# mLSTM by chunks of 128 tokens with carried states, in place of scores against all keys

## The diff under test

Keys are no longer scored against every query. For each head, the keys of each block are transposed and scaled by their gates (`turn_keys`, `scale_keys`), multiplied with the block's values and a column of ones (`deltas`), and added to a state of 128 by 129 that goes from block to block, forward and backward (`states`): 6 transposes and 10 products per head. A unit then scores its queries against its own block's 128 keys only, weights them for both directions, multiplies the weights with the values (129 columns, one product for each direction), and adds the query times the entering states (258 columns) scaled by a gate. The division by the denominator comes after, and the result of 128 by 128 is transposed once. The weights come out of the scores with the keys on partitions, so they are not transposed. The 128 by 128 triangle of each direction is masked once per layer, so GpSimd has no work per unit. The stage before writes the values with a one beside them, transposes 36 instead of 24 gate rows, and stores the running maxima in DRAM. The scores, the deltas and the turned keys each have one buffer in PSUM.

```diff
+            new = token_parts(m, 12 + i, tokens(m, 6), i * GC, by_act)
+            for t, p in enumerate(new):
+                p.store = lambda act, x, t=t, i=i: act.activation(
+                    value_pair(m, t, i).rearrange("p (e c) -> p e c", e=2)[:, :, 0:P], x.rearrange("p (e c) -> p e c", e=2),
+                    ACT.Copy, scale=UNSCALE)
+            parts += new
...
         def gate_columns(pe, bank):
             n = 0
-            for r in (M, log_f):
+            for r in (M, G, log_f):
                 for di in range(2):
-                    for t in range(6):
+                    for t in FORWARD if di == 0 else range(6):
                         out = pe.transpose(bank[:, n * 4:n * 4 + 4], r[:, di, t * P:(t + 1) * P], m.ident[0:4, 0:4])
                         n += 1
             return out
         def column_store(act, p):
-            act.activation(m.gcols[:, 0:48], p[:, 0:48], ACT.Copy)
-            return act.activation(m.gcols[:, 48:96], p[:, 48:96], ACT.Exp)
-
-        parts.append(Part(13, 96, 0, None, "act", column_store, before=(gsteps, 13), emit=gate_columns, cost=2.6))
+            act.activation(m.gcols[:, 0:96], p[:, 0:96], ACT.Copy)
+            return act.activation(m.gcols[:, 96:144], p[:, 96:144], ACT.Exp)
+        parts.append(Part(13, 144, 0, None, "act", column_store, before=(gsteps, 14), emit=gate_columns, cost=3.5))
...
+            yield g0 + 62.0
+            sp.wait_ge(gsteps, 12)
+            sp.dma_start(m.rows, M.rearrange("p d t -> p (d t)")).then_inc(rows_out, 16)
+            ends = m.ends.rearrange("o (d t h) -> (o d) h t", d=2, t=6)
+            sp.dma_start(ends[0, :, 0:2], M[:, 0, S + P - 1:T:P], allow_slow_non_contiguous=True).then_inc(rows_out, 16)
+            sp.dma_start(ends[0, :, 2:6], M[:, 0, P - 1:S:P], allow_slow_non_contiguous=True).then_inc(rows_out, 16)
+            sp.dma_start(ends[1, :, :], M[:, 1, 0:T:P], allow_slow_non_contiguous=True).then_inc(rows_out, 16)
             yield d.end + 20.0
-            sp.wait_ge(gsteps, 9)
-            sp.dma_start(m.rows, G.rearrange("p d t -> p (d t)")).then_inc(rows_out, 16)
-            sp.wait_ge(rows_out, 16)
+            sp.wait_ge(rows_out, 16 * 4)
...
+FORWARD = (4, 5, 0, 1, 2, 3)
+KEY_ORDER = (4, 5, 0, 3, 1, 2)
+STATE_ORDER = ((0, 4), (1, 5), (0, 5), (1, 4), (0, 0), (1, 3), (0, 1), (1, 2), (0, 2), (1, 1))
+NB = T // P
+VP = 2 * P + 1
+CW = P + 1
...
+def before_block(d, t):
+    if d == 1:
+        return t + 1 if t + 1 < NB else None
+    j = FORWARD.index(t)
+    return FORWARD[j - 1] if j else None
+def directions_in(t):
+    return [d for d in range(2) if before_block(d, t) is not None]
+def after_block(d, t):
+    return t - 1 if d == 1 else FORWARD[FORWARD.index(t) + 1]
...
+    score, turned_keys, turned_out, delta = ps[:, 0, 0:P], ps[:, 2, 0:P], ps[:, 4, 0:P], ps[:, 5, 0:CW]
+    inside = ps[:, 1, 0:2 * CW].rearrange("p (d c) -> p d c", d=2)
+    entering = ps[:, 3, 0:2 * CW].rearrange("p (d c) -> p d c", d=2)
...
-        d = Dense(m, wt, parts, (6, 7), dsems, extra=4.0 * len(units) + 10.0)
+        d = Dense(m, wt, parts, (6, 7), dsems, extra=2.2 * len(units) + 12.0)
+        start = 25.0
+        period = (d.span - start + 3.0) / (len(units) + 1.2)
+        def at(u, x):
+            return start + period * (u + x)
+        def key_at(h, i):
+            return 1.0 + 1.2 * i if h == 0 else at((h - 1) * nu, 0.8) + 0.11 * nu * period * i
+        def state_at(h, n):
+            return 4.0 + 1.4 * n if h == 0 else at((h - 1) * nu, 0.8) + nu * period * (0.12 + 0.085 * n)
...
+        def columns(dve):
+            yield -2.0
+            dve.wait_ge(mu_in, 16)
+            dve.tensor_tensor(X[:, 0:48], m.gcols[:, 48:96], mu, ALU.subtract)
+            dve.tensor_tensor(X[:, 48:68], mu[:, 0:20], m.gcols[:, 4:24], ALU.subtract)
+            dve.tensor_tensor(X[:, 68:88], mu[:, 28:48], m.gcols[:, 24:44], ALU.subtract)
+            dve.tensor_tensor(X[:, 88:108], mu[:, 0:20], mu[:, 4:24], ALU.subtract)
+            dve.tensor_tensor(X[:, 108:128], mu[:, 28:48], mu[:, 24:44], ALU.subtract).then_inc(columns_done, 1)
+        def column_exps(act):
+            yield -1.0
+            act.wait_ge(columns_done, 1)
+            act.activation(X, X, ACT.Exp).then_inc(columns_done, 1)
...
+        def turn_keys(pe):
+            for h in range(KB):
+                for i, t in enumerate(KEY_ORDER):
+                    n = NB * h + i
+                    yield key_at(h, i)
+                    pe.wait_ge(keys_scaled, n)
+                    pe.transpose(turned_keys, k[:, h, tokens_of(t)], m.ident[:, :]).then_inc(keys_turned, 1)
+        def scale_keys(act):
+            for h in range(KB):
+                for i, t in enumerate(KEY_ORDER):
+                    n = NB * h + i
+                    yield key_at(h, i) + 0.5
+                    if n == 0:
+                        act.wait_ge(columns_done, 2)
+                    act.wait_ge(keys_turned, n + 1)
+                    if h >= 1:
+                        act.wait_ge(delta_done, len(STATE_ORDER) * (h - 1) + last_use(t))
+                    for d_ in directions(t):
+                        out = act.activation(kw[:, t, d_, :], turned_keys, ACT.Copy, scale=rate(d_, h, t))
+                    out.then_inc(keys_scaled, 1)
+        def deltas(pe):
+            for h in range(KB):
+                for i, (d_, t) in enumerate(STATE_ORDER):
+                    n = len(STATE_ORDER) * h + i
+                    yield state_at(h, i)
+                    pe.wait_ge(keys_scaled, NB * h + KEY_ORDER.index(t) + 1)
+                    pe.wait_ge(state_done, n)
+                    pe.matmul(delta, kw[:, t, d_, :], value(h, t), start=True, stop=True, skip_group_check=True
+                              ).then_inc(delta_done, 1)
+        def states(dve):
+            for h in range(KB):
+                for i, (d_, t) in enumerate(STATE_ORDER):
+                    n = len(STATE_ORDER) * h + i
+                    yield state_at(h, i) + 0.6
+                    dve.wait_ge(delta_done, n + 1)
+                    if i == 0:
+                        dve.wait_ge(columns_done, 2)
+                        if h >= 2:
+                            dve.wait_ge(valued, nu * (h - 1))
+                    out = state[:, h % 2, after_block(d_, t), CW * d_:CW * d_ + CW]
+                    if i < 2:
+                        ins = dve.tensor_copy(out, delta)
+                    else:
+                        dve.wait_ge(state_done, n - 1)
+                        ins = dve.scalar_tensor_tensor(out, state[:, h % 2, t, CW * d_:CW * d_ + CW], decay(d_, h, t), delta,
+                                                       ALU.mult, ALU.add)
+                    ins.then_inc(state_done, 1)
+        def scores(pe):
+            for u, (h, t) in enumerate(units):
+                yield at(u, 0.3)
+                if u == 0:
+                    pe.wait_ge(norm.product, KB)
+                pe.wait_ge(weighted, u)
+                pe.matmul(score, k[:, h, tokens_of(t)], q[:, h, tokens_of(t)], start=True, stop=True, skip_group_check=True
+                          ).then_inc(scored, 1)
+        def arguments(dve):
+            for u, (h, t) in enumerate(units):
+                yield at(u, 0.0)
+                if u == 0:
+                    dve.wait_ge(mask_done, 3)
+                if t == 0:
+                    dve.wait_ge(rows_in[h % 2], 16 * (h // 2 + 1))
+                if u >= 2:
+                    dve.wait_ge(weighted, u - 1)
+                dve.scalar_tensor_tensor(E[:, u % 2], rows[h % 2][:, :, tokens_of(t)], -1.0, mask, ALU.mult, ALU.add
+                                         ).then_inc(argued, 1)
+        def exps(act):
+            for u, (h, t) in enumerate(units):
+                yield at(u, 0.15)
+                act.wait_ge(argued, u + 1)
+                for d_ in range(2):
+                    e = E[:, u % 2, d_, :]
+                    act.activation(e, e, ACT.Exp, bias=gate(1, d_, h, t)).then_inc(exp_done, 1)
+        def weights(dve):
+            for u, (h, t) in enumerate(units):
+                yield at(u, 0.5)
+                dve.wait_ge(exp_done, 2 * u + 2)
+                dve.wait_ge(scored, u + 1)
+                if u >= 2:
+                    dve.wait_ge(valued, u - 1)
+                dve.tensor_tensor(W[:, u % 2], score.unsqueeze(1).broadcast_to([P, 2, P]), E[:, u % 2], ALU.mult
+                                  ).then_inc(weighted, 1)
+        def needs_states(h, t):
+            made = [i + 1 for i, (d_, t_) in enumerate(STATE_ORDER) if before_block(d_, t) == t_]
+            return len(STATE_ORDER) * h + max(made)
+        def values(pe):
+            for u, (h, t) in enumerate(units):
+                yield at(u, 0.8)
+                pe.wait_ge(weighted, u + 1)
+                pe.wait_ge(state_done, needs_states(h, t))
+                pe.wait_ge(numbered, u)
+                for d_ in range(2):
```

(166 more changed lines are left out.)

## The computation

```python
def step(carry, xc):                      # mlstm_chunkwise, one chunk of one direction
    C, n, m = carry
    ...
    m_new = jnp.maximum(bL + m, jnp.max(g_s, axis=-1))
    w_s = jnp.exp(g_s - m_new[..., None])
    decay = jnp.exp(bL + m - m_new)
    C_new = decay[..., None, None] * C + jnp.einsum('bhs,bshk,bshv->bhkv', w_s, kc, vc)
    n_new = decay[..., None] * n + jnp.einsum('bhs,bshk->bhk', w_s, kc)
    ...
    qk = jnp.einsum('bthd,bshd->bhts', qc, kc) * jnp.exp(dmat - m_t[..., None])
    num = a_inter[..., None] * jnp.einsum('bthk,bhkv->bhtv', qc, C) + jnp.einsum('bhts,bshv->bhtv', qk, vc)
    den = a_inter * jnp.einsum('bthk,bhk->bht', qc, n) + jnp.sum(qk, axis=-1)
    h = num / jnp.maximum(jnp.abs(den), jnp.exp(-m_t))[..., None]
...
h_lat = hl_f + flip(hl_b)                 # both directions are added
```

## The kernel as it stood

| what | us |
|---|---|
| median of 3 runs (lowest to highest) | 3227.22 (3226.51 to 3233.28) |
| the profiled execution: its own time | 3231.95 |
| the profiled execution: its span in the trace | 3230.2 |
| busy: TensorE matmuls (PE) | 3075.8 (95%) |
| busy: VectorE (DVE) | 1810.1 (56%) |
| busy: ScalarE (ACT) | 1267.8 (39%) |
| busy: GpSimd (POOL) | 93.6 (3%) |

### Profiler output for the unedited kernel

One profiled execution on the slowest core, in us unless ns is written; L12 is line 12 of the kernel. 1 busy time (PEld: TensorE's weight loads), 2 busy tenths in 40 slices (PEclk: granted clock), 3 DMA queues, 4 the chain that ended last, 5 costly groups with the idle time before them and its releaser, 6 DMA issues. The chain is left out here.

```text
span 3230.2 us, 47386 instructions
## 1 busy us (share of the span) xinstructions
PE 3075.8 (95%) x19244; PEld 1842.9 (57%) x19244; DVE 1810.1 (56%) x3234; ACT 1267.8 (39%) x2383; POOL 93.6 (3%) x180
## 2 busy tenths in 40 slices
PE   7999989999999999999999989999999889999998
PEld 3575756756656556746655464464445556664444
DVE  6237667655534545767565576663333548853333
ACT  3234444344432324444344343442322237743322
POOL 0000002100000000001000000000000001100000
PEclk8999999999999999999999999999999999999999
DMA  7411111031122221121322322123322320033222
GB/s 311 156 55 40 40 64 60 27 133 40 53 102 77 92 79 54 40 79 67 109 79 79 131 105 92 66 88 108 104 85 99 126 81 2 2 105 104 96 90 89
DMA packets 53027, 275.16 MB, mean 85 GB/s; under 512 B 6309, under 2 KB 10021, under 8 KB 32205
## 3 DMA queue, kind: packets, MB, share of 16 engines
q1 hardware_dynamic: 52637, 272.01, 24.1%
q10 hardware_dynamic: 176, 0.13, 0.0%
HBM read 263.55 MB, written 6.34 MB: 84 GB/s over the span
## 5 line engine op out<-in xcount | busy, mean ns | idle before, releaser
L313 PE MATMUL banks<-h_sb,wsplit_sb 128*128 128x512 f16 (+2 forms) x8256 | 1574.4, 348 | 41.4 <-PEq L86 16.7
L313 PEld LDWEIGHTS banks<-h_sb,wsplit_sb 128*128 128x128 f16 x8256 | 802.2, 98 | 768.7 <-issue 88.7
L298 DVE SCALAR_TENSOR_TENSOR wsplit_sb<-ring_sb,wsplit_sb 128x1024 f16<-128x1024 f32 (+2 forms) x428 | 470.6, 1113 | 440.3 <-ACT wsplit_sb L288 438.0
L288 ACT ACTIVATE wsplit_sb<-ring_sb 128x1024 f16<-128x1024 f32 (+2 forms) x428 | 405.1, 962 | 628.3 <-PE banks L313 606.2
L313 PE MATMUL banks<-quads,wsplit_sb 128*128 128x512 f16 (+2 forms) x3300 | 589.6, 337 | 4.6 <-PEq L86 4.6
L313 PEld LDWEIGHTS banks<-quads,wsplit_sb 128*128 128x128 f16 x3300 | 321.7, 98 | 256.1 <-issue 11.7
L313 PE MATMUL banks<-wsplit_sb,h_sb 128*128 128x256 f16 x2112 | 240.3, 274 | 0.0
L313 PEld LDWEIGHTS banks<-wsplit_sb,h_sb 128*128 128x128 f16 x2112 | 207.0, 98 | 31.3 <-issue 6.0
L532 ACT ACTIVATE quads<-banks 128x256 f32<-128x256 f32 (+2 forms) x198 | 89.3, 453 | 283.6 <-PE banks L313 283.3
L619 PE MATMUL banks<-quads 64*128 64x256 f32 (+3 forms) x432 | 112.2, 504 | 26.8 <-DVE W_sb L1432 18.2
L674 ACT ACTIVATE work_sb<-banks 128x768 f32<-128x768 f32 (+1 forms) x80 | 57.9, 724 | 134.0 <-PE banks L631 133.9
(11 more groups left out here) (336 smaller groups left out, 2882.0 us busy)
## 6 DMA issues: line engine op xcount, KB each, us to landing
ring_sb<-in_w_in SPq DMA_DIRECT2D x52, 1024.0 KB, 4.9
ring_sb<-in_w_ffn SPq DMA_DIRECT2D x44, 1024.0 KB, 4.9
ring_sb<-in_w_merge SPq DMA_DIRECT2D x48, 768.0 KB, 4.2
ring_sb<-in_w_ffn SPq DMA_DIRECT2D x32, 704.0 KB, 4.0
quads<-in_w_mod SPq DMA_DIRECT2D x12, 1024.0 KB, 24.4
x_sb<-in_w_mod SPq DMA_DIRECT2D x12, 1024.0 KB, 7.4
ring_sb<-in_w_ab SPq DMA_DIRECT2D x12, 1024.0 KB, 4.9
ring_sb<-in_w_nsa SPq DMA_DIRECT2D x10, 1024.0 KB, 4.9
```

The lines of the kernel that those rows point to most:

```text
L288: act.activation(m.wsplit[:, s, 0, half * n:half * n + n], m.ring[:, s, half * n:half * n + n], ACT.Copy, scale=WSCALE).then_inc(w.hi[s], 1)
L298: dve.scalar_tensor_tensor(m.wsplit[:, s, 1, half * n:half * n + n], m.ring[:, s, half * n:half * n + n], WSCALE, m.wsplit[:, s, 0, half * ...
L313: mm = pe.matmul(p.bank, *p.terms(k, pw, px), start=(p.opens and k == 0 and z == 0), stop=(p.closes and k == p.depth - 1 and z == 2))
```

## Timing with the edit

The kernel now needs 1.4% less time.

The changed kernel takes 3184.86 us (median of 4 runs, 3179.86 to 3185.54) against 3230.25 us (4 runs, three of them those of the table above, 3226.51 to 3233.31) for the kernel before on the same chip: ratio 0.9857, 95% interval 0.9844 to 0.9869. That is 45 us less.

What follows compares the result with a forecast made beforehand. TensorE was taken to bound both mLSTM stages. About 42 us less of its work (20.3 + 21.3) and a few us returned by freed VectorE, against 5 us charged for round trips, gave 3189 us, range 3170 to 3212.

Steps and rivals of the forecast that it cites:

- A unit's price on TensorE: In both mLSTM stages, a unit's TensorE time falls from 3.29 us to 1.23: score, two inner products, entering states, one transpose.
- Every matmul taken away shortens the stage: In both mLSTM stages, TensorE is the bound, so about 42 us less of its work shortens them if it stays fed.
- A few us return because VectorE is freed: Weight exponentials, products and masks shrink on VectorE, for which TensorE waited 11.7 us; that may return a few us.
- 5 us charged for round trips at the stage's start: New round trips, and ten state steps competing with the head norm at the stage's start, cost 5 us.
- The way to slower: Round trips stall TensorE over 1 us in each of 40 units and 10 at each start; near 3245 us, slower 0.04.

## Looking back

### Why the prediction was right

The forecast was 3189 us, 38 less than before, and 3184.86 was measured. The main cause of the 45 us is the TensorE work that the change takes away. TensorE bounds both mLSTM stages; its busy time there fell from 370.8 to 328.5 us, by 42.3, and the stages became 43.2 us shorter, of 47.2 us in the whole span. With 41.8 us of unread f32 products put back into the changed kernel, it took 3224.06 us against 3184.86 without them and 3230.79 for the kernel before.

- **A unit's price on TensorE.** The forecast priced the new unit at 1.23 us by the columns of its products, from the passes of the kernel before, and it took 1.21 by the timeline; a unit over all keys had taken 3.29. With 2.9 us per head for the states the forecast sum was 42 us, and the busy time fell by 42.3. This step held, though the match to 0.3 us is finer than the sum deserves: busy time holds the clock too (with the start reordered, as told below, the same instructions were busy 5.1 us less, at a mean clock of 1.00 and 0.99 instead of 0.97). The price per column carried over: in the timeline each f32 product starts where the columns of the one before are through, also between dense products.
- **Every matmul taken away shortens the stage.** Held: of the 41.8 us of products put back, 39.2 came back in the time.
- **A few us return because VectorE is freed.** The size was off: TensorE's waits for VectorE's normalized weights, 14.0 us in the first layer and 4.2 in the second, vanished altogether. In the longest three of them, of 6.15, 3.49 and 2.27 us, VectorE was at work for 5.87, 3.28 and 2.10 us, on the steps that led to those weights and on what stood between them in its order. What counted was where that work stood: 73.5 us of copies put back on VectorE, behind each new unit's weights, cost 3.3 us by the medians. That the long chain of old steps alone made the waits was not tested.
- **5 us charged for round trips at the stage's start.** The mechanism was right in part, and this was the mis-sized term. TensorE stood 4.4 us (4.5 in the second layer) for the first scaled keys, 4.1 (3.3) for state steps and in the first layer 4.1 for the head norm's result: 20.4 us of new waits. The forecast named the state steps and the head norm; it had not seen that ScalarE's exponential of the gate columns waits for running maxima that come back from DRAM and holds the work behind it. Starting the first head's keys and states 11 us later, and putting that exponential behind the head norm's squares on ScalarE, brought 3167.53 us: the start's order had cost about 16 us (17.3 by the medians, 16.3 by the two stages), not 5. With the later start alone the kernel took 3180.11 us, which its interval does not tell from 3184.86. The exponential's move without the later start wasn't tried, so whether the gain needs both is open.
- **The two errors cancelled, and that was luck.** 18.2 us of waits went where a few were forecast, and 20.4 us came where 5 were charged. Idle time of TensorE in the two stages was 26.9 us before and 26.0 after, so the sum of TensorE's work alone came out as the answer. By layer the cancelling shows: 20.3 and 21.3 us were forecast, 26.8 and 16.4 measured. The first layer lost 14.0 us of old waits, the second only 4.2, and both paid for the start.
- **The way to slower,** a stall of over 1 us in each of 40 units, did not come: in the first layer's 24 units, the waits for weights and normalized outputs were 0.5 us together, and the second layer's stage shows none. Once the units run, the round trips stay hidden; that two units in flight are the reason is likely by the program's order, and was not tested.

The granted clock moved with the waits. In the changed kernel it was 0.91 in each of the three windows of 20 us from 420 to 480 us and 0.83 from 1380 to 1400, means of the two levels of 1.2 and 2.4 GHz, around the places where TensorE had stood still; with the start reordered the first layer's stage had 1.00. The Trainium skill, "TensorE: Matmul & The Clock Gate", Part 1, says that "the default state is throttled, and activity releases the throttle"; the traces here agree, with a mean of 0.97 in the first layer's stage where TensorE was idle for 14.8 us and 1.00 where it was idle for 8.7.

The span outside the two stages was 4 us shorter too. Before the first mLSTM stage 2.9 us of it appear, but the start of that stage also lay anywhere from 421.15 to 424.04 us in the later runs; what caused this was not tested. Nor was a second buffer for the state products in PSUM, the memory that TensorE writes to, tried: the stage's products hold all eight of its banks.

### What to carry to other kernels

Where TensorE is busy for nearly all of a stage, price a change of algorithm by the columns it takes from TensorE, start to start in the timeline, and expect that sum. Then look at the first 20 us of the stage for what a new preparation step puts ahead of others in an in-order engine: here one small exponential, waiting for data that came by DRAM, held squares that did not need it, and the start's order was worth about 16 us beside a gain of 45. When waits go and other waits come, count both; equal idle time before and after does not mean that nothing waits any more.

### What the runs showed of the hardware

An f32 product of 128 columns against a 128 by 128 stationary block shows as two records and takes 0.22 us from start to start, an f32 transpose of the same size one record and 0.11 us. That makes the transposes of the weights, which the change saves, half as dear as a product of their size. A copy of 128 by 768 f32 on VectorE with both operands in SBUF took 0.557 us back to back, less than the 0.655 us that a scaling of the same size by a column took in the kernel before. Why was not tested; in that stage of the kernel before GpSimd was busy too, for 34.5 us, and in this one for 0.85.
